# Packing the used rows of a gathered table into dense tiles, in one layer on eight cores

**Profile.** How to read it: one execution, slowest core, us unless ns; L and a number is a source line. 1 busy time by engine, 2 the same in 40 slices (tenths; PEclk the granted TensorE clock), 3 DMA queues, 4 the chain that set the end, 5 groups by cost and what they waited for, 6 DMA issues and landing times.

```text
span 473.8 us, 4334 instructions; the slowest of 8 cores (468.1 to 473.8 us)
## 1 busy us (share of the span) xinstructions
PE 255.0 (54%) x1606; PEld 97.3 (21%) x1606; DVE 125.7 (27%) x245; ACT 32.8 (7%) x58; POOL 66.4 (14%) x73
## 2 busy tenths in 40 slices
PE   0599899977965665557655543400000007665644
PEld 0486354213821222100022211100000000000000
DVE  0322121000400000000020350479989980000001
ACT  2411210000010000200000010000010001000000
POOL 3000000000000000000000047003434444332000
PEclk9998888888865555755559675555555555667796
DMA  7999999999999999999999999999999999999970
GB/s 231 337 339 344 344 331 342 344 329 342 349 337 333 330 349 343 332 344 347 342 322 344 336 345 342 340 344 332 313 344 326 349 344 342 333 333 318 350 265 37
DMA packets 22492, 154.54 MB, mean 326 GB/s; under 512 B 3453, under 2 KB 3453, under 8 KB 3713
## 3 DMA queue, kind: packets, MB, share of 16 engines
q1 hardware_dynamic: 13104, 94.64, 59.0%
q0 software_dynamic: 9216, 59.31, 37.1%
q10 hardware_dynamic: 152, 0.32, 0.3%
HBM read 161.80 MB, written 0.26 MB: 342 GB/s over the span
## 4 chain that ended last, share of the span: by engine, by line
SPq 41%; DMA 34%; PE 10%; issue 10%; DVE 3%; ACT 1%; DVEq 0%; ACTq 0%; POOLq 0%
SPq L224 41%; DMA ring<-expert_v,v_idx 16%; DMA ring<-weights 9%; DMA ring<-expert_u,idx 7%; PE ps L311 3%; PE ps L278 2%; DMA x_nat<-x_window 2%; PE ps L446 2%; PE ps L301 1%; DVE xnT L758 0%; PE ps L318 0%; ACT x_nat L468 0%; PE ps L291 0%; PE ps L435 0%; DVE x_nat L693 0%
## 5 line engine op out<-in xcount | busy, mean ns | idle before, releaser
L446 PE MATMUL ps<-ring,x_nat 128*32 128x512 f32 x256 | 50.4, 876 | 114.9 <-DMA ring<-expert_v,v_idx 114.9
L278 PE MATMUL ps<-ring,xnT 128*32 128x256 f32 (+1 forms) x512 | 75.2, 601 | 25.8 <-DMA ring<-weights 25.8
L250 POOL DMA_INDIRECT ring<-expert_u,idx x32 | 30.1, 941 | 309.8 <-DVE idx L722 264.3
L758 DVE SCALAR_TENSOR_TENSOR xnT<-ring,ps 128x2048 f32<-128x2048 f32 x32 | 71.1, 2283 | 1.9 <-DMA ring<-expert_u,idx 1.2
L278 PEld LDWEIGHTS ps<-ring,xnT 128*32 128x32 f32 (+1 forms) x512 | 25.6, 149 | 75.2 <-issue 71.6
L446 PEld LDWEIGHTS ps<-ring,x_nat 128*32 128x32 f32 x256 | 7.0, 128 | 158.1 <-issue 158.1
L404 PE MATMUL ps<-ring,mixT 128*32 128x512 f32 x128 | 28.8, 988 | 19.2 <-DMA ring<-weights 18.4
L259 POOL DMA_INDIRECT ring<-expert_v,v_idx x32 | 31.5, 985 | 47.5 <-DVE xnT L758 24.3
L278 PE MATMUL ps<-ring,work 128*32 128x256 f32 x256 | 23.3, 506 | 23.7 <-DMA ring<-weights 23.7
L784 DVE TENSOR_TENSOR work<-ps,g_final 128x512 f32<-128x512 f32 x1 | 0.7, 692 | 76.3 <-ACT work L541 76.3
L278 PEld LDWEIGHTS ps<-ring,work 128*32 128x32 f32 x256 | 9.4, 135 | 37.8 <-issue 36.4
(11 more groups left out here) (161 smaller groups left out, 154.0 us busy)
## 6 DMA issues: line engine op xcount, KB each, us to landing
ring<-weights SPq DMA_DIRECT2D x88, 1024.0 KB, 33.6
x_nat<-x_window SPq DMA_DIRECT2D x2, 1024.0 KB, 9.1
ring<-expert_u,idx POOLq DMA_INDIRECT x32, 30.0
ring<-expert_v,v_idx POOLq DMA_INDIRECT x32, 36.7
smalls<-small ACTq DMA_DIRECT2D x1, 297.5 KB, 7.8
out<-work SPq DMA_DIRECT2D x1, 256.0 KB, 2.0
sxT<-gains ACTq DMA_DIRECT2D x1, 18.0 KB
```

What stands on the lines that cost most here:

```text
L250: pool.indirect_dma_start(ring[:, slot(n), :], None, expert_u, bass.IndirectOffsetOnAxis(ap=idx[:, g, k:k + 1], axis=0))\
L278: last = nc.tensor.matmul(ps[g * rows_of:(g + 1) * rows_of, bank, 0:width], lhs(k, g), w[:, kk * 1024 + g * width:kk * 1024 + (g + 1) * wi ...
L446: last = nc.tensor.matmul(ps[b * OWN:(b + 1) * OWN, 4, :], spread[:, g, k, :], v[:, b * BLOCK:(b + 1) * BLOCK], start=False, stop=g == 1 a ...
L758: nc.vector.scalar_tensor_tensor(out=products[k % 2], in0=u, scalar=1.0, in1=x_rep, op0=ALU.mult, op1=ALU.mult, accum_out=dots[:, g, k:k + ...
```

**Timings so far.**

| | before |
|---|---|
| time, median of 3 runs | 474.87 us (474.37 to 475.11) |
| the profiled execution: its own time / span of the slowest core, 6 | 475.66 us / 473.8 us |
| spans of the eight cores | 468.1 to 473.8 us |
| bytes of the queue of the gathers (both tables) | 59.31 MB |
| mean DMA rate over the span | 326 GB/s |
| busy: PE, DVE, POOL | 255.0, 125.7, 66.4 us |
| last `expert_v` tile landed, cores 2, 5, 0, 6 | 461.0, 464.3, 464.8, 462.3 us |
| matmuls after it, cores 2, 5, 0 (one tile) and 6 (three tiles) | 1.10, 1.10, 1.90 and 5.56 us |

**Task.**

```python
D_MODEL = 2048; SEQ = 256; N_KEYS = 128; N_EXPERTS = N_KEYS * N_KEYS
PEER_HEADS = 8; PEER_TOPK = 16; D_KEY = 256

def peer_ffn(xn, w_query, sub_keys_1, sub_keys_2, expert_u, expert_v):
    ...
    q = (xf @ w_query).reshape(t, PEER_HEADS, D_KEY)
    q1, q2 = q[..., :D_KEY // 2], q[..., D_KEY // 2:]
    s1 = jnp.einsum('thd,nd->thn', q1, sub_keys_1)
    s2 = jnp.einsum('thd,nd->thn', q2, sub_keys_2)
    v1, i1 = lax.top_k(s1, PEER_TOPK)
    v2, i2 = lax.top_k(s2, PEER_TOPK)
    cand = (v1[..., :, None] + v2[..., None, :]).reshape(t, PEER_HEADS, PEER_TOPK * PEER_TOPK)
    sc, ci = lax.top_k(cand, PEER_TOPK)
    ...
    idx = jnp.take_along_axis(i1, a, axis=-1) * N_KEYS + jnp.take_along_axis(i2, bsel, axis=-1)
    gate = jax.nn.softmax(sc.astype(jnp.float32), axis=-1).astype(xn.dtype)
    ...
        u = jnp.take(expert_u, ib, axis=0)
        act = jax.nn.gelu(jnp.einsum('td,thkd->thk', xb, u), approximate=False)
        vv = jnp.take(expert_v, ib, axis=0)
        return jnp.einsum('thk,thkd->td', gb * act, vv)

def reference(...):
    ...   # projections, short convolution and mLSTM, output projection
    xn2 = rmsnorm(x, norm_ffn_g[layer])
    x = x + peer_ffn(xn2, w_query[layer], sub_keys_1[layer], sub_keys_2[layer],
                     expert_u[layer], expert_v[layer])
    return rmsnorm(x, norm_final_g)
```

**Modification.** For each group the 16 x 128 pairs are numbered: a pair with a nonzero coefficient gets a rank, counted by column (a scan of column sums) and inside a column by matmuls with a triangular and an all-ones matrix. A rank gives a tile (rank >> 7) and a spot in it (rank & 127; `spot_order` says which partition). Sixteen matmuls with one-hot matrices, added up in PSUM, carry index, coefficient and token of each pair to its place. The used pairs then fill the first tiles of a group without gaps, and the rest hold indices beyond the table. The gathers and the sums take the tiles of a group from the last (empty) to the first (full). TensorE packs both groups before it sums the first tile. The ranks, the one-hot matrices and the new coefficient matrix are computed on VectorE, for group 0 between the dots of group 1.

```diff
@@ -110,7 +110,7 @@
         col = lambda i, n=1: stat[:, i:i + n]
         X_SQ, X_MS, X_ROOT, X_INV, X_TMP = (col(2 * i, 2) for i in range(5))
         M_MAX, F_OWN, M_T, LIMIT, NQ, DEN = (col(10 + i) for i in range(6))
 
 
         area = x_nat[:, :, :].rearrange("p a d -> p (a d)")
@@ -134,12 +134,23 @@
 
         spread = after_window(2 * TOPK * OWN).rearrange("p (g k t) -> p g k t", g=2, t=OWN)
         idx, v_idx = sb("idx", [P, 2, TOPK], U32), sb("v_idx", [P, 2, TOPK], U32)
-        unused = after_window(TOPK)
+        used = after_window(TOPK)
+        fields = after_window(3 * TOPK).rearrange("p (k f) -> p k f", f=3)
+        rank_i = after_window(TOPK).bitcast(U32)
+        spot_i, spot_f = pairs(TOPK).bitcast(U32), pairs(TOPK)
+        in_tile = after_window(TOPK * TOPK).rearrange("p (k j) -> p k j", j=TOPK)
+        sent = after_window(3 * TOPK * TOPK).rearrange("p (k f j) -> p k f j", f=3, j=TOPK)
+        to_spot = sxT
+        earlier, spot_order, all_ones = rows[:, 0, 0:P], rows[:, 1, 0:P], ONES[:, 0:P]
+        token = place[:, 0:OWN]
         products = [xnT[:, i * UC:(i + 1) * UC, :].rearrange("p k t -> p (k t)") for i in range(2)]
 
         ps = ctx.enter_context(nc.psum_tensor("ps", [P, 8, 512], F32))
         flat = ps[:, :, :].rearrange("p b n -> p (b n)")
         chunks = flat.rearrange("p (k t) -> p k t", t=T)
+        ahead_of = lambda g: ps[:, 7 - g, T:T + TOPK]
+        in_column = lambda g: ps[:, 7 - g, T + TOPK:T + 2 * TOPK]
+        packed = lambda g: ps[:, 7 - g, T + 2 * TOPK:T + 5 * TOPK]
         x_rep = flat[:, 0:D]
 
         gathered = [sem(f"gathered{s}") for s in range(SLOTS)]
@@ -174,6 +185,8 @@
         s_done, s_copied, soft_in, soft_out, idx_ready, acts_ready, v_idx_ready, spread_ready = (
             sem("s_done"), sem("s_copied"), sem("soft_in"), sem("soft_out"), sem("idx_ready"), sem("acts_ready"),
             sem("v_idx_ready"), sem("spread_ready"))
+        order_ready, used_ready, ranked, sent_ready, moved = (
+            sem("order_ready"), sem("used_ready"), sem("ranked"), sem("sent_ready"), sem("moved"))
         out_ready = sem("out_ready")
 
 
@@ -240,6 +253,12 @@
                     src = part("gate_w").rearrange("p (k n) -> p k n", k=C)[:, :, g * NH:(g + 1) * NH]
                     nc.gpsimd.tensor_copy(gate_w[:, g, :, :].rearrange("p k (h t) -> p k h t", h=NH),
                                           src.unsqueeze(3).broadcast_to([P, C, NH, OWN])).then_inc(gate_w_ready, 1)
+
+                pool.wait_ge(sw_ready, 1)
+                pool.affine_select(out=earlier, in_=all_ones, compare_op=ALU.is_ge, fill=0.0, base=-1,
+                                   pattern=[[1, P]], channel_multiplier=-1).then_inc(order_ready, 1)
+                pool.iota(spot_order, [[8, 2], [64, 2], [1, 8], [16, 4]], base=0, channel_multiplier=0,
+                          allow_small_or_imprecise_dtypes=True).then_inc(order_ready, 1)
 
                 for g in range(2):
                     for k in range(TOPK):
@@ -258,7 +277,7 @@
                         free_slot(pool, n)
                         pool.indirect_dma_start(
                             ring[:, slot(n), :], None, expert_v,
-                            bass.IndirectOffsetOnAxis(ap=v_idx[:, g, k:k + 1], axis=0),
+                            bass.IndirectOffsetOnAxis(ap=v_idx[:, g, TOPK - 1 - k:TOPK - k], axis=0),
                             bounds_check=NK * NK - 1, oob_is_err=False).then_inc(gathered[slot(n)], 16)
 
             @block.tensor
@@ -438,12 +457,22 @@
 
 
                 nc.tensor.matmul(ps[:, 4, :], ident, x1, start=True, stop=False, skip_group_check=True)
+                pe.wait_ge(order_ready, 2)
+                for g in range(2):
+                    pe.wait_ge(used_ready, g + 1)
+                    nc.tensor.matmul(ahead_of(g), earlier, used, start=True, stop=True)
+                    nc.tensor.matmul(in_column(g), all_ones, used, start=True, stop=True).then_inc(ranked, 1)
+                    pe.wait_ge(sent_ready, g + 1)
+                    for k in range(TOPK):
+                        last = nc.tensor.matmul(packed(g), to_spot[:, k, :], sent[:, k, :, :].rearrange("p f j -> p (f j)"),
+                                                start=k == 0, stop=k == TOPK - 1)
+                    last.then_inc(moved, 1)
                 for g in range(2):
                     pe.wait_ge(spread_ready, g + 1)
                     for k in range(TOPK):
                         v = weight_tile(v_tile(g, k))
                         for b in range(4):
-                            last = nc.tensor.matmul(ps[b * OWN:(b + 1) * OWN, 4, :], spread[:, g, k, :],
+                            last = nc.tensor.matmul(ps[b * OWN:(b + 1) * OWN, 4, :], spread[:, g, TOPK - 1 - k, :],
                                                     v[:, b * BLOCK:(b + 1) * BLOCK], start=False,
                                                     stop=g == 1 and k == TOPK - 1, skip_group_check=True)
                         last.then_inc(summed, 1)
@@ -762,22 +791,63 @@
 
                     dve.wait_ge(acts_ready, g + 1)
                     chain(nc.vector.tensor_tensor(acts[:, g, :], acts[:, g, :], gate[:, g, :], ALU.mult))
-
-                    chain(nc.vector.tensor_scalar(unused, acts[:, g, :], 0.0, float(NK * NK), ALU.is_equal, ALU.mult))
-                    nc.vector.tensor_tensor(v_idx[:, g, :], unused, idx[:, g, :], ALU.add).then_inc(v_idx_ready, 1)
-                    nc.vector.tensor_tensor(spread[:, g, :, :], acts[:, g, :].unsqueeze(2).broadcast_to([P, TOPK, OWN]),
-                                            same_token[:, 0:OWN].unsqueeze(1).broadcast_to([P, TOPK, OWN]), ALU.mult)\
-                        .then_inc(spread_ready, 1)
-
+                    nc.vector.tensor_copy(fields[:, :, 1], acts[:, g, :])
+                    nc.vector.tensor_scalar(used, acts[:, g, :], 0.0, None, ALU.not_equal).then_inc(used_ready, 1)
+                    dve.wait_ge(used_ready, g + 1)
+                    nc.vector.scalar_tensor_tensor(out=fields[:, :, 0], in0=idx[:, g, :], scalar=-float(NK * NK), in1=used,
+                                                   op0=ALU.add, op1=ALU.mult)
+                    chain(nc.vector.tensor_scalar(fields[:, :, 2], used, OWN_TOKEN, None, ALU.mult))
+
+                def pack(g):
+
+                    tiles, spots = [P, TOPK, TOPK], [P, TOPK, P]
+                    dve.wait_ge(ranked, g + 1)
+                    chain(nc.vector.tensor_tensor_scan(idx_f, ONES[:, 0:TOPK], in_column(g), 0.0, ALU.mult, ALU.add))
+                    chain(nc.vector.tensor_tensor(idx_f, idx_f, in_column(g), ALU.subtract))
+                    chain(nc.vector.tensor_tensor(rank_i, idx_f, ahead_of(g), ALU.add))
+                    nc.vector.tensor_scalar(spot_i[:, 0, :], rank_i, 7, None, ALU.logical_shift_right)
+                    chain(nc.vector.tensor_scalar(spot_i[:, 1, :], rank_i, P - 1, None, ALU.bitwise_and))
+                    chain(nc.vector.tensor_copy(spot_f[:, :, :], spot_i[:, :, :]))
+                    dve.wait_ge(order_ready, 2)
+                    nc.vector.tensor_tensor(to_spot[:, :, :], spot_order.unsqueeze(1).broadcast_to(spots),
+                                            spot_f[:, 1, :].unsqueeze(2).broadcast_to(spots), ALU.is_equal)
+                    chain(nc.vector.tensor_tensor(in_tile, iota16.unsqueeze(1).broadcast_to(tiles),
+                                                  spot_f[:, 0, :].unsqueeze(2).broadcast_to(tiles), ALU.is_equal))
+                    nc.vector.tensor_tensor(sent, fields.unsqueeze(3).broadcast_to([P, TOPK, 3, TOPK]),
+                                            in_tile.unsqueeze(2).broadcast_to([P, TOPK, 3, TOPK]), ALU.mult)\
+                        .then_inc(sent_ready, 1)
+
+                def unpack(g):
+
+                    per_token = [P, TOPK, OWN]
+                    dve.wait_ge(moved, g + 1)
+                    new_idx, new_act, new_token = (packed(g)[:, i * TOPK:(i + 1) * TOPK] for i in range(3))
+                    nc.vector.tensor_scalar(v_idx[:, g, :], new_idx, float(NK * NK), None, ALU.add).then_inc(v_idx_ready, 1)
+                    chain(nc.vector.tensor_tensor(spread[:, g, :, :], token.unsqueeze(1).broadcast_to(per_token),
+                                                  new_token.unsqueeze(2).broadcast_to(per_token), ALU.is_equal))
+                    nc.vector.tensor_tensor(spread[:, g, :, :], spread[:, g, :, :],
+                                            new_act.unsqueeze(2).broadcast_to(per_token), ALU.mult).then_inc(spread_ready, 1)
+
+                chain(nc.vector.tensor_tensor(cand[:, 0:OWN], same_token[:, 0:OWN], token, ALU.mult))
+                chain(nc.vector.tensor_reduce(OWN_TOKEN, cand[:, 0:OWN], AX_X, ALU.add))
                 query_turned(0)
                 choose(0)
                 query_turned(1)
                 choose(1)
                 dve.wait_ge(rep_done, 1)
-                for g in range(2):
```

(18 more changed lines are left out.)

**Predicted.** The prediction took the sixteen DMA engines, at about 340 GB/s, to set the pace while experts are gathered and summed. Landing -2 us and fewer last tiles -4 us made -6 us: 469.0 us, range 465.5 to 475.0 us.

**Effect.** Change in run time: +0.35%.

The changed kernel takes 476.31 us (median of 20 runs, 473.68 to 479.25), the kernel before, beside it, 474.84 us. The ratio is 1.0035, with a 95% interval from 1.0020 to 1.0049: slower by about 1.7 us. The profiled execution took 476.27 us; its slowest core, now core 0, has a span of 474.0 us, the others 470.6 to 472.3 us.

What follows compares the result with a forecast made beforehand.

Steps and rivals of the forecast that it cites:

- the gain expected at the end: End of the second table's gathers and sums: evenly finishing engines and fewer tiles left, -2 - 4 = -6 us.
- The first group's 12.9 MB keep the queue fed from about 387 to 424 us, so this is hidden.: Between the groups' gathers: second group's indices coming near 413 instead of 392 us cost nothing, as requests stay queued.
- The lateness: VectorE's packing work: dots end near 399 instead of 391 us, second group's indices come near 413 instead of 392 us.
- Spread evenly over full tiles that takes 9.8 us at 340 GB/s: landing near 460.5 us.: Last gathers: 3.35 MB moved from 450 to 465 us, spread evenly, lands near 460.5 instead of 462.3 us; -2 us.
- And then one tile, 1.1 to 1.9 us, instead of three.: TensorE's sums after the last landing: one tile, 1.1 to 1.9 us, instead of three taking 5.56 us; -4 us.
- The sum of -6 us: Whole kernel: -2 us from the last tile's landing and -4 us from fewer tiles left to sum.
- Back to back I expect the high clock and 1.1 us.: TensorE's 32 tile sums starting near 413 us: 1.1 us each, against 1.5 us each needed by 461 us.
- The forecast slower case: TensorE's sums: clock stays 0.50, 1.9 us a tile, 32 tiles end at 474 us, kernel about 481 us; slower overall 0.13.
- The 48 short matmuls of the forecast: Packing's added TensorE work: 48 short matmuls, beside about 7 us of vector work a group.

Runs made afterwards that it cites:

- the early sums alone: Changed kernel, but TensorE sums the first group's first seven tiles between its two packing stages; empty tiles still first: 474.82 us, ratio 1.0013 to the kernel before.
- dense, full tiles first, early sums: Changed kernel with six full second-group tiles ahead of empty ones and seven first-group tiles summed between packing stages: 473.58 us, ratio 0.9982 to the kernel before.
- rows in place, early sums: Changed kernel's packing work with indices and coefficients from unpacked places, four tiles summed between packing stages: 474.54 us, ratio 1.0013 to the kernel before.

**Why the prediction was wrong.**

469.0 us were forecast, 476.31 us were measured: the kernel got 0.35% slower.

**Main cause.** The DMA engines set the pace, and the change lets them run dry once, near 420 us: on core 0 of the changed kernel they moved 61 GB/s at 420 to 425 us, at a share of 0.20, and lost 5.7 us of transfer. With full tiles gathered ahead of the empty ones and with TensorE summing seven tiles before it packs the second group, that stretch was gone and the kernel took 0.9982 of the time before, instead of 1.0035: the dry stretch costs 0.53%, 2.5 us, more than the dense tiles bring. Step by step: the packing's late chain with every row left in place gave 1.0030; dense tiles with the full ones first brought it back to 1.0000; with the empty ones first it is 1.0035. So the late chain and the empty requests each cost about 0.3%, and the dense tiles pay for one of them. Each ratio is good to about 0.2%, and where in the kernel the late chain costs its share is not shown, since no core came near running dry in the profile of that kernel.

**Where the forecast lost most.** The change was to gain 5.9 us. Without the dry stretch it gained 0.18%, 0.9 us. So of the 7.3 us between forecast and measurement about 5 lie in the gain expected at the end, and about 2.5 in the dry stretch, which turned a small gain (its interval, 0.9961 to 1.0003, just reaches none) into a loss.

**"The first group's 12.9 MB keep the queue fed from about 387 to 424 us, so this is hidden."** This step failed. The lateness was forecast well, indices near 413 us; they came between 410.0 and 414.6 us. What was left out is what lies between indices and rows. On core 0 the first gather waited for a slot that TensorE frees, until 417.3 us, and then four tiles with no or hardly any row went first, 1.3 us of issue each. The first full tile was asked for only at 422.9 us, its rows started at 425.9 us, and what was queued before had been started by 423.5 us. With the full tiles ahead alone the ratio fell from 1.0035 to 1.0000, with the early sums alone to 1.0013. The packing's work without any moved row, and thus without empty tiles, still gave 1.0030, and with early sums 1.0013.

**"Spread evenly over full tiles that takes 9.8 us at 340 GB/s: landing near 460.5 us."** This step failed as well: it took the whole uneven end for the work of chance, by which rows are skipped. In the kernel without the dry stretch the two groups are dense, only one tile of each partly filled, and the shares still fell over 10 us, on core 0 as 0.98, 0.49, 0.04 from 450 us; the last tiles landed at 459.0 to 464.4 us, 462.1 us on average, and the mean uneven end (last sums, less the time at which the bytes would have come at 340 GB/s) was 4.0 us, against 5.6 us in the kernel before. The traces show where the rest comes from. They hold sixteen increments of the semaphore of each gather, which are read here as one from each of the 16 DMA engines; the time from the first to the last tells how far the engines are apart (means over the cores, tiles with all sixteen on record):

| kernel | first table, last 8 tiles, us | second table, first group, us | second table, last tile, us |
|---|---|---|---|
| before | 5.8 | 8.1 | 10.0 |
| changed | 5.4 | 5.4 | 2.3 |
| dense, full tiles first, early sums | 6.3 | 6.2 | 5.2 |
| rows in place, early sums | 6.7 | 8.1 | 7.8 |

So the engines were already 5 to 7 us apart when the first table ended, of which every row is read. Skipping by chance adds to that and dense tiles add nothing, but they take nothing off either. On core 0 of the third kernel the sixteenth increment came 3.9 to 5.6 us behind the fifteenth in each of the 32 tiles of the second table: one engine was late all the way. Why it lags, and which it is, stays open.

The even end of the changed kernel (1.9 us) goes mostly with the dry stretch itself, as far as one execution shows: in it the four cores with shares of 0.58 and less at 420 to 425 us end 1.3 to 1.6 us uneven, the two that never ran dry 3.4 and 2.8 us. Engines that are ahead idle there while those behind catch up: on core 0 the increments of a tile lie 4.6 to 6.5 us apart up to the gather issued at 398.54 us, and 0.9 us in the first tile with rows behind the pause. That is likely also why 5.7 us of lost transfer on the worst core cost only 2.5 us.

The Trainium skill ("DMA: Bandwidth & Descriptors", section "The descriptor swizzle") says that a transfer of 1 MB to 128 partitions gives each of 16 engines eight of them, by a formula that the one-hot order of the change matches. By it a full tile is even and only the partly filled one could differ; the trace shows the uneven end all the same. The same page ("Latency and other measured facts") reports that engines 7 and 15 are usually slower than the others, with a cause that it calls a guess. A lag that stays with equal rows agrees with it; that it is these two engines no run here shows.

**"And then one tile, 1.1 to 1.9 us, instead of three."** This was worth -4 us of the forecast. The three tiles were a misreading of a merged row. The 24 matmuls of core 6 in the kernel before follow the landing of the third-last tile. TensorE's weight loads, which start 0.1 us behind each landing, split them:

```profile
462.43 0.23 PEld L446 LDWEIGHTS ps<-ring,x_nat 128*32 128x32 f32 x8 [1.98 <-issue]
462.46 5.53 PE L446 MATMUL ps<-ring,x_nat 128*32 128x512 f32 x24 [1.10 <-DMA ring<-expert_v,v_idx]
464.32 0.23 PEld L446 LDWEIGHTS ps<-ring,x_nat 128*32 128x32 f32 x8 [1.66 <-issue]
465.87 0.39 PEld L446 LDWEIGHTS ps<-ring,x_nat 128*32 128x32 f32 x8 [1.32 <-issue]
```

Its last tile landed at 465.8 us, not at 462.3 us, and one tile of 2.1 us was left, as one tile was left on every core before and after. The sum of -6 us is nearly the same by the right rows (landing -5.3 us, last tile up to -1 us), so what failed is the landing alone. The last tile took 1.1 us on six of the eight cores before and 1.9 to 2.1 us on all after the change, since the granted clock stood at 0.50, 1.2 GHz, in nearly all windows from 450 us. That is 0.9 us in the other direction. With the rows left in place, the same chain and early sums it took 1.1 to 1.2 us.

**"Back to back I expect the high clock and 1.1 us."** Right. In the windows from 420 to 430 us it was granted 1.00, and the backlog on core 0, begun at 414.5 us, was gone by about 440 us. The forecast slower case, a clock of 0.50 throughout the sums, did not occur; the loss came by another road. The 48 short matmuls of the forecast are 36 in the diff, 72 records in the page.

The terms close roughly: chain without dry stretch +0.13%, dense tiles -0.31%, dry stretch +0.53%, together +0.35%. They close because they are differences of the same ratios; each is good to about 0.2 to 0.3%, and by the medians they are +0.18%, -0.20% and +0.34%.

**What to carry to other kernels.**

When a queue of requests hides a late result, follow the delay to the first request that moves bytes, with slot waits and empty requests in between, on the core where it is latest, and not to the result itself. Put requests that carry nothing where the queue is deep, never where it is about to run dry. A tail in which the engines finish unequally is no proof that their loads are unequal: look how far apart they already are where the stretch begins, before crediting a change with evening them out. And split a merged row of matmuls by its weight loads before reading it as work that was left over.

**What was not expected of the hardware.**

A gather whose 128 indices all lie beyond the table still costs GpSimd the full 0.99 us, and the next one starts 1.3 us after it. With equal rows in nearly all tiles, and no dry stretch, the last sums began up to 6.4 us after an even end (core 0 of the kernel with full tiles first and early sums), where one of sixteen increments was about 5 us late in tile after tile, while the cores of the changed kernel whose supply paused near 420 us were within 1.3 to 1.6 us of it.
